# The final RMSNorm's lower columns on GpSimd and ScalarE, in a one-core diffusion backbone layer

## The diff under test

VectorE keeps the sums, the reciprocals and the upper half of every chunk. For chunks 0 to 2 the lower half is made on GpSimd in two passes: `fin` x weight as soon as the sum is there, then x reciprocal. For chunk 3 VectorE makes `fin` x weight, and ScalarE scales it by the reciprocal. VectorE's order becomes: sums of 0 and 1; scale and upper half of 0, sum of 2; scale and upper half of 1, sum of 3; scale and upper half of 2; product, scale and upper half of 3. SyncE stores in the same order, with a semaphore for each maker. `low_ready` and `scale_ready` take the places of semaphores that are free by then.

```diff
@@ sync
         for c in range(NCH):
             for q in range(2):
-                sp.wait_ge(out_ready, 2 * c + q + 1)
+                low = (low_ready, LOW0 + c + 1) if c < NCH - 1 else (std3, NCH + 1)
+                sp.wait_ge(*((out_ready, c + 1) if q else low))
                 sp.dma_start(out[c * P:c * P + P, q * S:q * S + S], orow[:, c, q * S:q * S + S]).then_inc(out_done, 16)
@@ scalar
+        act.wait_ge(scale_ready, SCALE0 + NCH + 1)
+        A(orow[:, NCH - 1, 0:S], orow[:, NCH - 1, 0:S], ACT.Copy, scale=rs3[:, 2, NCH - 1:NCH]).then_inc(*t(std3))
@@ vector
-        def rows_norm(c):
+        def row_scale(c):
             v.wait_ge(std3, c + 1)
-            if c == 0:
-                v.wait_ge(const_in, 48)
-            link(V_.reciprocal(rs3[:, 2, c:c + 1], rs3[:, 1, c:c + 1]))
-            for q in range(2):
-                o = slice(q * S, q * S + S)
-                ins = V_.scalar_tensor_tensor(orow[:, c, o], bk(c) if q else fin[:, c, o], rs3[:, 2, c:c + 1], gfr[q][:, :], ALU.mult, ALU.mult)
-                ins.then_inc(*t(out_ready))
+            V_.reciprocal(rs3[:, 2, c:c + 1], rs3[:, 1, c:c + 1]).then_inc(*t(scale_ready, SCALE0 + c + 1 + c // (NCH - 1)))
+            t.settle()
+
+        def high_out(c):
+            V_.scalar_tensor_tensor(orow[:, c, S:D], bk(c), rs3[:, 2, c:c + 1], gfr[1][:, :], ALU.mult, ALU.mult).then_inc(out_ready, 1)
...
-        for c in range(NCH):
-            rows_sum(c)
-            if c == 1:
-                rows_norm(0)
-        for c in range(1, NCH):
-            rows_norm(c)
+        rows_sum(0)
+        rows_sum(1)
+        v.wait_ge(const_in, 48)
+        for c in range(NCH - 1):
+            row_scale(c)
+            high_out(c)
+            if c + 2 < NCH:
+                rows_sum(c + 2)
+        v.wait_ge(fin_ready, NCH)
+        TT(orow[:, NCH - 1, 0:S], fin[:, NCH - 1, 0:S], gfr[0][:, :], ALU.mult).then_inc(scale_ready, 1)
+        row_scale(NCH - 1)
+        high_out(NCH - 1)
@@ gpsimd
+        for c in range(NCH - 1):
+            g_.wait_ge(fin_ready, c + 1)
+            if c == 0:
+                g_.wait_ge(const_in, 48)
+            low = orow[:, c, 0:S]
+            G_.tensor_tensor(low, fin[:, c, 0:S], gfr[0][:, :], ALU.mult).then_inc(*t(pool_c))
+            t.settle()
+            g_.wait_ge(scale_ready, SCALE0 + c + 1)
+            G_.tensor_tensor(low.unsqueeze(1), low.unsqueeze(1), hb(rs3[:, 2, c:c + 1], S), ALU.mult).then_inc(low_ready, 1)
```

More of the change, by code:

```diff
@@ L516, in build @@
         [sem(f"{name}{h}") for h in range(2)] for name in "at_full at_ready y_full y_read y_out xr_in".split()]
-    w13_free, idx_used, ohs_ready, rows_home = map(sem, "w13_free idx_used ohs_ready rows_home".split())
+    w13_free, idx_used, ohs_ready, scale_ready = map(sem, "w13_free idx_used ohs_ready scale_ready".split())
     idx_ready = [sem(f"idx_ready{q}") for q in range(4)]
+    SCALE0 = 0
+    low_ready, LOW0 = xd_ready, 2 * NCH
     w_in = [[sem(f"w_in{j}_{k}") for k in range(3)] for j in range(SLOTS)]
@@ L703, in _ @@
             sp.wait_ge(y_out[h], last * 16 + 16)
-            sp.sem_inc(rows_home, 1)
+            sp.sem_inc(idx_used, 1)
         for c in range(NCH):
```

## The computation

```python
def _rmsnorm(x, g):
    xf = x.astype(jnp.float32)
    y = xf * lax.rsqrt(jnp.mean(xf * xf, axis=-1, keepdims=True) + EPS)
    return y.astype(x.dtype) * g
...
        f = _moe(h2.reshape(-1, d), w_router, router_bias, ...)
        x = x + mod[5][:, None] * f.reshape(b, s, d)     # x: (1, 512, 1024)
    return _rmsnorm(x, final_norm_w)
```

## Where the time went without the edit

| what | value |
|---|---|
| time, median of 3 runs | 1125.4 us (1124.54 to 1126.83) |
| the profiled execution's own time | 1126.53 us |
| its span in the trace | 1124.7 us |
| busy: TensorE, VectorE, ScalarE, GpSimd | 1072.2, 563.6, 321.2, 175.3 us |
| chain that ended last, shares of the stretch 1103 to 1125 us | load of `gat` 49.9%, VectorE at `orow` 16.3% |
| granted TensorE clock, mean | 0.994 |

### Profiler output for the unedited kernel

One profiled execution on the slowest core, in us unless ns is written; L12 is line 12 of the kernel. 1 busy time (PEld: TensorE's weight loads), 2 busy tenths in 40 slices (PEclk: granted clock), 3 DMA queues, 4 the chain that ended last, 5 costly groups with the idle time before them and its releaser, 6 DMA issues.

```text
span 1124.7 us, 16336 instructions
## 1 busy us (share of the span) xinstructions
PE 1072.2 (95%) x5795; PEld 684.5 (61%) x5795; DVE 563.6 (50%) x1007; ACT 321.2 (29%) x563; POOL 175.3 (16%) x255
## 2 busy tenths in 40 slices
PE   6999999999999999999999998999999999978986
PEld 4788888888777777877888775333333333322333
DVE  4777777667776778776644547121111121111214
ACT  4543222226544654533533342000000000000003
POOL 0000020001110324452000100222121121211220
PEclk9999999999999999999999999999999999999999
DMA  9522756540111222332222889999999999999975
GB/s 383 209 94 83 282 175 242 207 169 20 57 57 57 77 75 95 113 113 88 100 94 77 335 338 349 417 422 423 425 425 423 424 424 426 427 426 423 424 312 232
DMA packets 41995, 279.52 MB, mean 249 GB/s; under 512 B 7802, under 2 KB 8186, under 8 KB 30144
## 3 DMA queue, kind: packets, MB, share of 16 engines
q1 hardware_dynamic: 34496, 264.68, 58.6%
q0 software_dynamic: 7424, 13.80, 3.5%
HBM read 273.84 MB, written 13.40 MB: 255 GB/s over the span
## 4 chain that ended last, share of the span: by engine, by line
PE 77%; DMA 14%; DVE 5%; ACT 2%; issue 2%; SPq 0%; POOL 0%; DVEq 0%; POOLq 0%; ACTq 0%
PE psum L719 73%; DMA ering<-in_wb 6%; DMA ering<-in_wa 4%; PE psum L1069 2%; PE psum L735 1%; DMA gat<-expert_rows 1%; DMA xr<-token_rows,tabt 1%; DMA Hx<-in_xT 1%; PE psum L759 1%; DMA xr<-token_rows,idx 1%; DVE ring_lo L1601 0%; DVE amx L1888 0%; DVE sc L1877 0%; DVE orow L2202 0%; ACT hcx L1287 0%
## 5 line engine op out<-in xcount | busy, mean ns | idle before, releaser
L719 PE MATMUL psum<-ering,xs 128*64 128x512 f32 x1056 | 238.4, 603 | 17.4 <-DMA ering<-in_wa 7.8
L719 PE MATMUL psum<-Hhi,ring_hi 128*128 128x512 f32 x472 | 188.1, 399 | 0.2
L719 PE MATMUL psum<-Hlo,ring_hi 128*128 128x512 f32 x472 | 185.4, 393 | 0.2 <-DVE Hlo L1601 0.2
L719 PE MATMUL psum<-Hhi,ring_lo 128*128 128x512 f32 x472 | 183.4, 391 | 0.0
L719 PEld LDWEIGHTS psum<-ering,xs 128*64 128x64 f32 x1056 | 74.8, 138 | 160.0 <-issue 144.0
L1601 DVE TENSOR_TENSOR ring_lo<-ring,ring_hi 128x1024 fp32r<-128x1024 f32 x87 | 107.0, 1230 | 100.0 <-ACT ring_hi L1287 98.6
L1601 DVE TENSOR_TENSOR sg<-sg,psum 128x256 f32<-128x256 f32 x66 | 27.8, 421 | 238.8 <-ACT sg L1287 237.7
L719 PE MATMUL psum<-ering,at 128*64 128x512 f32 x528 | 119.5, 598 | 2.6 <-ACT at L1287 2.5
L1287 ACT ACTIVATE ring_hi<-ring 128x1024 fp32r<-128x1024 f32 x87 | 92.2, 1060 | 68.3 <-DMA ring<-in_stream 43.1
L719 PEld LDWEIGHTS psum<-Hhi,ring_hi 128*128 128x128 f32 x472 | 88.9, 188 | 20.2 <-issue 1.0
L719 PEld LDWEIGHTS psum<-Hhi,ring_lo 128*128 128x128 f32 x472 | 88.6, 188 | 19.7
(11 more groups left out here) (358 smaller groups left out, 1417.5 us busy)
## 6 DMA issues: line engine op xcount, KB each, us to landing
ering<-in_w SPq DMA_DIRECT2D x28, 2048.0 KB, 20.6
ering<-in_wb SPq DMA_DIRECT2D x28, 2048.0 KB, 26.7
ering<-in_wa SPq DMA_DIRECT2D x28, 2048.0 KB, 22.0
ring<-in_stream SPq DMA_DIRECT2D x87, 512.0 KB, 4.1
ada_ring<-in_stream SPq DMA_DIRECT2D x32, 512.0 KB, 3.6
ada<-in_adaw SPq DMA_DIRECT2D x4, 2048.0 KB, 10.3
Am<-decay_rows POOLq DMA_DIRECT2D x8, 512.0 KB, 4.3
gat<-expert_rows SPq DMA_DIRECT2D x4, 1024.0 KB, 7.9
```

The costliest lines, as they stand in the source:

```text
L719: return nc.tensor.matmul(out, lhsT, rhs, start=start, stop=stop)
```

## Measured

The kernel needs nearly the same time, 0.36% more.

The changed kernel took 1131.82 us (median of 9 runs, 1128.24 to 1132.8); the kernel before took 1127.16 us (9 runs, 1124.54 to 1128.68). The ratio is 1.0036, with a 95% interval of 1.0023 to 1.0048: slower by 0.36%, about 4 us (4.7 us between the two medians). The profiled execution of the changed kernel took 1131.97 us, with a span of 1130.1 us.

A forecast was written before the change was run, and what follows sets the result against it. After the fourth sum VectorE bounds the old tail, to 1122.15 us; the new finish at about 1120.6 is 1.55 sooner, less up to 0.4 for store issue. Gain 1.2 to 1.5, hence 1124.1 us, range 1122.9 to 1125.3.

The forecast's parts named there:

- should not show: Tail, GpSimd: six passes of 512 columns, third chunk done near 1119 us, ahead of the last chunk, so no cost.
- The condition of the forecast: Tail: GpSimd finishes its part of the third chunk, near 1119 us, ahead of the last chunk.
- the end of the fourth chunk's sum: Tail, VectorE: stays at 1117.59 us, as VectorE should be free at about 1116 under the new order.
- GpSimd's passes at 1.15 us: Tail, GpSimd: length of each 512-column pass, taken from its nearest row in the old profile.
- the way to a slower end: Tail: GpSimd's passes take 2.3 us, ending about 1124; last chunk's stores queue, end 1128.2 us; slower had chance 0.04.
- the finish after it: After the last root at 1119.57: some 0.25, then VectorE's 0.75 beside ScalarE's 0.63; ends about 1120.6, 1.55 us sooner.
- the queue of the two last store issues: SyncE: both last stores ready almost together, one issue takes 0.46 us, so up to 0.4 us is given back.

## Afterwards

### Why the prediction was wrong

The prediction was 1124.1 us, 0.12% faster, with a range to 1125.3; the kernel took 1131.82, 0.36% slower. The forecast started from a median of 1125.4 us over 3 runs of the kernel before, which over 9 runs is 1127.16; so it stands as 1.3 us less against a measured 4 us more. Times of the changed kernel's end are given below on the clock of the kernel before: less the 0.88 us by which, in the profiled executions, everything after the expert loop began later (1.63 us for the variant with GpSimd's passes cut to 8 columns).

- **Main cause, and the step that failed: GpSimd's drain at the end of the program.** The forecast ended the kernel with the last store and treated GpSimd as a maker of store data alone, which "should not show" if its part of the third chunk was done before the last chunk. What an engine still does after its last instruction was put at nothing, without a reason. But the program also waits for GpSimd to drain, about 8.2 us after its last instruction. In the profile of the changed kernel (times as traced) that drain ends at 1129.95 us, 3.7 us after the stores have landed at 1126.2. Shown by a memset of 0.11 us put at the end of GpSimd's work in the old kernel (at 1119.4 us), with nothing else changed: 1130.92 against 1127.07 us, ratio 1.0036 (1.0024 to 1.0048), as large as the whole change. The condition of the forecast was even met in the variant with GpSimd's passes cut to 8 columns, where GpSimd was done at 1118.0, before the last chunk, and the drain set the end all the same. The drain row was in the trace of the kernel before: 8.16 us from 1104.2, over at 1112.4 and hidden behind the 12 us of work that followed. The forecast has no term for it.
- **Second cause: GpSimd and VectorE hold each other up.** The forecast left the end of the fourth chunk's sum where it was and took GpSimd's passes at 1.15 us. VectorE's sum pass over two operands in SBUF (0.75 us) took 1.64 beside a GpSimd product, and the product took 1.71; the fourth sum ended 2.0 us later, and GpSimd's last pass ended at 1120.85, where about 1119 was forecast. A VectorE pass with one operand in PSUM kept 0.75. With GpSimd ending its work early, the sum beside a product was stretched and the next one, without a GpSimd neighbour, was not. The Trainium skill, SBUF — State Buffer, section "Who interferes with whom", says that a VectorE instruction with two SBUF inputs contends with a GpSimd instruction that reads SBUF, and that one with at most one such input, outside the 2-port perf modes, does not; the trace agrees (1.64 against 0.75 us). The forecast named slower GpSimd passes only as the way to a slower end, by a longer queue of GpSimd work in front of the stores (1128.2 us), and did not count what they do to VectorE's sums. That queue did not come about: the last wait before a store, 0.9 us, was for ScalarE.
- **How the two add up.** Without GpSimd's passes the kernel took 1125.86 us, 0.9989 of the old time (0.9976 to 1.0001). With them at 8 columns, so that the drain remains and the contention goes, it took 1129.03, ratio 1.0017 (1.0004 to 1.0029). At full width, with both, it took 1131.82, ratio 1.0036. By these medians the drain costs 3.2 us and contention 2.8 more. Contention counts twice: it delays the stores (landed at 1125.3, against 1123.4 with 8 columns), and it pushes GpSimd's last pass, and with it the drain, back: that pass ends 2.8 us later (1120.85 against 1118.0), of which 0.84 is its own greater length (1.04 against 0.20) and 2.0 the late sum ahead of it. Without a late drain the stores alone would have ended the program about 1.0 us later than before: an estimate, from 1125.3 against 1124.3 in the kernel before.
- **What was right.** Two steps held once GpSimd's passes were cut to 8 columns: the fourth sum stayed where it was (1117.60 measured, 1117.59 forecast), and the finish after it, VectorE and ScalarE side by side, ended at 1120.57 (1120.6 forecast). In the changed kernel that finish took 2.96 us after the late sum, where 3.0 was forecast. The stores then landed 0.9 us sooner than before, where 1.2 to 1.5 was forecast: of the 1.58 us gained, 0.44 went to the queue of the two last store issues (up to 0.4 was allowed for), and from the last issue to the landing it took 0.2 us longer than before, for which no run shows the cause. ScalarE's copy took 0.72 us where 0.63 was taken, but ended no later than VectorE's pass. These gains were real, but the drain, which ended later, hid them.

### What to carry to other kernels

This program ended with the latest of all its engines' ends, and the last instruction of an engine was not its end: before an idle engine gets work near the end, read its own drain row at the last line and add it to that engine's last instruction. Here GpSimd work must be over some 8.2 us before the last store lands, or it sets the time, however small it is. Before work moves to GpSimd, look at which VectorE passes will run beside it: here those that read two operands from SBUF stretched, from 0.75 to as much as 1.64 us, while those that read one from PSUM kept their 0.75.

### What the runs showed of the hardware

GpSimd's drain was not expected. It took 8.159 us after an indirect transfer in the old kernel, and also behind a pass of 512 columns, in the kernel whose GpSimd work ended early; 8.294 us from the start of a memset of 0.11 us, 8.411 from the start of a pass of 0.20, and 9.251 from the start of a pass of 1.04. Less those instructions it is 8.16 to 8.21 us in all six traces, whatever came before it and whenever it began. TensorE's drain took 2.03 us in each of them. The drains of VectorE and ScalarE end with their last pass, or within 0.1 us of it. Why GpSimd's takes so long was not tried.
